# Pairing the modulation chunks in the mixed groups of a diffusion step: M M L L M M L L in place of M L M L M L M L

## The chip, the cores and the metric

The kernel runs on one core of one Trainium2 chip. The metric is the time of one execution in device microseconds (us). PE is the matrix engine, PEld its weight loads, DVE the vector engine, ACT the scalar engine, POOL the general engine, and SP the engine whose queue issues nearly all loads here.

## The reference, cut to what matters

One step of a two-layer backbone over 128 context tokens and 128 latent tokens. Layer 0 mixes tokens by attention, layer 1 by a scan, and each layer ends in an MLP. Every sub-layer is modulated by six vectors per layer, which are a product of the two conditioning vectors with a 2048 x 12288 matrix:

```python
def ada_mod(cond, w, b):
    m = jax.nn.silu(cond) @ w + b
    return jnp.split(m[:, None, :], 6, axis=-1)
...
hp = modulate(rms_norm(xp, norm_mix[i]), mp[0], mp[1])
qp, kp, vp = qkv_heads(hp, na_wqkv[j])
xp = xp + mp[5] * (jnp.square(jax.nn.relu(hp @ mlp_w1[i])) @ mlp_w2[i])
```

All is float32. There are two kinds of weight matrices: those of the products (q, k, v, output, MLP, scan), which meet 256 token columns, and the modulation matrices, which meet only two conditioning vectors.

## The kernel before, in words

**Chunks.** All weights go through four slots of one buffer, `raw`, in chunks of 1 MB (128 partitions x 4 tiles x 512 columns). Chunk number T lies in slot T % 4. SP's queue issues the loads strictly in the order of T (L351), and each waits until chunk T - 4 has left the slot.

**Product chunk (L).** A group of 512 output columns takes four product chunks, q = 0 to 3. ACT rounds a chunk to `w_hi` (L455) and DVE puts the rest into `w_lo` (L706), each in two halves (both are the function `split`, one copy for each engine); there are two such buffers, so the split of product chunk k waits until PE has read product chunk k - 2. A slot is free again once `w_lo` is written. PE then does 16 pairs of matmuls, one of 256 columns with `w_lo` (L1113) and one of 512 with `w_hi` (L1114), into four banks. After the fourth chunk ACT copies half of each bank to `U` (L502) and DVE adds the other half (L796) and finishes the group: one operation in the q, k, v and z phases, eight in the residual phases, three in the up phases of the MLP.

**Modulation chunk (M).** It needs no split. PE multiplies it as it landed: 8 matmuls with 32 weight columns each (L1096) into one bank, `MROW`, over four chunks. The slot is free once PE has read it. After the fourth, ACT copies `MROW` to `m_rows` (L491), and at the end of the group PE turns these rows into columns with four small products (L1144, called C below). PE starts C only when `m_rows` is written.

**Phases.** A phase is a run of groups. "M" phases hold only modulation chunks, "L" phases only product chunks, "LM" phases both, 4 of each a group. LM phases are q, k, v and the output product of layer 0 (4 groups each), the four up phases of layer 0's MLP (4 groups each; between them lie down phases, which are L), and z of layer 1 (8 groups): 40 groups, 160 chunks of each kind. The order inside a group is `PAT["LM"]`.

**Order on ACT in a group** (`phase`, ACT's copy): the splits of the group's product chunks but the first; the split of the *next* group's first product chunk (`split_ahead`); then the copy to `m_rows`; then the four copies to `U`. DVE has the same splits, then its additions, and at the third position of the next group the finishing and the modulation bias, ahead of that group's second split. Where the next phase follows a normalization (`after_norm`) and begins with a modulation chunk, `split_ahead` returns nothing; there `norm` splits the first product chunk early and `first_splits` says after which quarter of the normalized operand the others are split.

Of the kernel before, what the change touches and what calls it, by code (L numbers as in the profile page):

```python
# [53 lines left out]
PAT = {  # L54
    "M": [("M", q) for q in range(4)],
    "L": [("L", q) for q in range(4)],
    "LM": [(t, q) for q in range(4) for t in ("M", "L")],
}


# [51 lines left out]
def program(nc, ins, outs):  # L112
# [18 lines left out]
    def read_count(T, u):  # L131

        p = owner[T]
        return 4 * nth[T] + 4 if by_block(p, (T - p.T0) % p.m) else 4 * nth[T] + 2 * (u + 1)

    ctx = ExitStack()
    with ctx:
# [147 lines left out]
        def first_splits(p):  # L285


            if p.pat == "LM":
                return {0: ((), (2,)), 1: ((), (3, 4)), 2: ((), (5, 6)), 3: ((), (7,))}
            return {0: ((), ()), 1: ((), ()), 2: ((2,), ()), 3: ((3,), ())}  # L290

        after_norm = {1, 5, 13, 16, 18}
# [1 line left out]
        def first_l(p):  # L294
            return [t for t, _ in p.chunks].index("L") if "L" in p.pat else None
# [140 lines left out]
        def _(act):  # L436
# [8 lines left out]
            def split(T, rate, shift):  # L445

                if typ_of[T] == "M":
                    return
                n, k = CH_KT // 2 * owner[T].width, nth[T]
                for u in range(2):  # L450
                    if u == 0:
                        act.wait_ge(raw_in[T % RAW_SLOTS], 16 * (T // RAW_SLOTS + 1))
                    if k >= 2:
                        act.wait_ge(w_read, read_count(l_chunks[k - 2], u))
                    nc.scalar.activation(w_hi[:, k % 2, u * n:(u + 1) * n], raw[:, T % RAW_SLOTS, u * n:(u + 1) * n],  # L455
                                         ACT.Copy).then_inc(hi_ready, 1)

            def squares(batches):

                for t in batches:  # L460
                    nc.scalar.activation(SQ[:, 4 * t:4 * t + 4, :], X[:, 4 * t:4 * t + 4, :],
                                         ACT.Square).then_inc(sq_ready, 1)
# [47 lines left out]
            def norm_root():  # L510
                norms[0] += 1
                act.wait_ge(stat_ready, norms[0])
                act.wait_ge(init, 1)
                nc.scalar.activation(rbc[:, :], STAT[:, 0:TOK], ACT.Sqrt, scale=1.0 / D,
                                     bias=col[:, 3:4]).then_inc(rms_root, 1)

            def norm(g_done, p):

                if g_done is not None:
                    act.wait_ge(group_out, g_done)  # L520
                squares(range(3, 4) if g_done is not None else range(4))
                split(p.T0 + 1, p.m, 0)
                norm_root()
                n0 = 4 * (norms[0] - 1)
                for t in range(4):
                    act.wait_ge(scaled, n0 + t + 1)
                    nc.scalar.activation(HL[:, 4 * t:4 * t + 4, 0:TOK], SQ[:, 4 * t:4 * t + 4, :],  # L527
                                         ACT.Copy).then_inc(oper_hi, 1)
                    for c in first_splits(p)[t][0] + first_splits(p)[t][1]:
                        split(p.T0 + c, p.m, 0)  # L530
# [6 lines left out]
            phase(0)  # L537
            act.wait_ge(x_in, 8)
            norm(None, ph[1])
            phase(1)  # L540
            phase(2)
# [38 lines left out]
            phase(4, norm_next=True)  # L580
            act.wait_ge(kvout, 32)
            norm(G_END["wo"], ph[5])
            for k in range(5, 13):
                phase(k, norm_next=k == 12)
            norm(G_END["down0_3"], ph[13])
            phase(13)

# [77 lines left out]
            for t in range(8):  # L665
                act.wait_ge(y_sc, t + 1)
                dst = (HL, HID)[t // 4]
                nc.scalar.activation(dst[:, 4 * (t % 4):4 * (t % 4) + 4, 0:TOK], ROOM[:, 4 * t:4 * t + 4, :],
                                     ACT.Copy).then_inc(y_hi, 1)
                if t < 4:  # L670
                    for c in first_splits(ph[16])[t][0] + first_splits(ph[16])[t][1]:
                        split(ph[16].T0 + c, 4, 0)
# [17 lines left out]
        def _(dve):  # L690
# [3 lines left out]
            def link(i):  # L694
                dsteps[0] += 1
                i.then_inc(dve_step, 1)
                dve.wait_ge(dve_step, dsteps[0])

            def split(T, rate, shift):
                if typ_of[T] == "M":  # L700
                    return
                n, k = CH_KT // 2 * owner[T].width, nth[T]
                for u in range(2):
                    dve.wait_ge(hi_ready, 2 * k + u + 1)
                    s = slice(u * n, (u + 1) * n)
                    nc.vector.tensor_tensor(w_lo[:, k % 2, s], raw[:, T % RAW_SLOTS, s], w_hi[:, k % 2, s],  # L706
                                            ALU.subtract).then_inc(lo_ready, 1)
# [99 lines left out]
            def norm(layer, scale, shift_, gain, p=None, last=False):  # L807

                k = norms[0]
                norms[0] += 1  # L810
                if not last:
                    dve.wait_ge(mod_out, 1 + max(p.M0 + p.n for p in ph if "M" in p.pat and p.T0 < cur[0]))
                    g = gain.unsqueeze(2).to_broadcast([P, KT, 2])
                    link(nc.vector.scalar_tensor_tensor(modA[:, :, :], modv[:, layer, scale:scale + KT, :], 1.0, g,
                                                        ALU.add, ALU.mult))
                    split(p.T0 + 1, p.m, 0)
                dve.wait_ge(rms_root, k + 1)
                link(nc.vector.reciprocal(rbc[:, :], rbc[:, :]))
                r4 = rbc[:, :].unsqueeze(1).to_broadcast([P, 4, TOK])

                def lo(t):
                    dve.wait_ge(oper_hi, 4 * k + t + 1)
                    s = slice(4 * t, 4 * t + 4)
                    nc.vector.tensor_tensor(HL[:, s, TOK:2 * TOK], SQ[:, s, :], HL[:, s, 0:TOK],  # L824
                                            ALU.subtract).then_inc(oper, 1)
                for t in range(4):
                    s = slice(4 * t, 4 * t + 4)
                    if last:
                        link(nc.vector.tensor_tensor(SQ[:, s, :], X[:, s, :], r4, ALU.mult))
                        g4 = gain[:, s].unsqueeze(2).to_broadcast([P, 4, TOK])  # L830
                        nc.vector.tensor_tensor(SQ[:, s, :], SQ[:, s, :], g4, ALU.mult).then_inc(f_sc, 1)
                        continue
                    v = SQ[:, s, :].rearrange("p t (r c) -> p (t r) c", r=2)
                    for j in range(4 * t, 4 * t + 4):
                        for r in range(2):
                            c = slice(r * SEQ, (r + 1) * SEQ)
                            i = nc.vector.scalar_tensor_tensor(SQ[:, j, c], X[:, j, c], modA[:, j, r:r + 1],
                                                               rbc[:, c], ALU.mult, ALU.mult)
                    link(i)
                    b = modv[:, layer, shift_ + 4 * t:shift_ + 4 * t + 4, :].rearrange("p t r -> p (t r)") \  # L840
                        .unsqueeze(2).to_broadcast([P, 8, SEQ])
                    nc.vector.tensor_tensor(v, v, b, ALU.add).then_inc(scaled, 1)  # L842
                    before, after = first_splits(p)[t]
                    for c in before:
                        split(p.T0 + c, p.m, 0)
                    lo(t)
                    for c in after:
                        split(p.T0 + c, p.m, 0)
# [19 lines left out]
            for h in range(2):  # L868
                q = slice(64 * h, 64 * h + 64)
# [8 lines left out]
            dve.wait_ge(x_in, 8)  # L878
            cur[0] = ph[1].T0
            norm(0, KT, 0, PAR[:, 1, 96:112], ph[1])  # L880
            phase(1)
            phase(2)
# [31 lines left out]
            dve.wait_ge(kvout, 32)  # L914
            cur[0] = ph[5].T0
            norm(0, 4 * KT, 3 * KT, PAR[:, 2, 96:112], ph[5])
            for k in range(5, 13):
                phase(k)
            cur[0] = ph[13].T0
            norm(1, KT, 0, PAR[:, 1, 112:128], ph[13])  # L920
            phase(13)

# [501 lines left out]
```

## Time and profile before

| | |
|---|---|
| median of 3 runs | 3166.64 us (3164.01 to 3168.09) |
| profiled execution, its own time | 3163.15 us |
| span from its first to its last instruction | 3161.4 us |
| PE busy | 2960.7 us, 94% of the span |
| DVE busy, ACT busy | 1767.1 us (56%), 1295.7 us (41%) |
| mean granted TensorE clock | 0.964 |

The profiled execution is one of its own and not among the three runs. About 1.75 us of it lies outside the span. Times in rows are counted from the span's first instruction.

### The profile page before, as it was taken

To read this page: it belongs to the slowest core of one execution; us is meant where nothing else is said; L and a number is where in the kernel's file an instruction comes from. 1 tells how busy PE (TensorE), PEld (TensorE's weight loads), DVE (VectorE), ACT (ScalarE), POOL (GpSimd) and SP (SyncE) were. 2 spreads that over 40 slices of the span, in tenths; PEclk is the share of its full clock that TensorE was granted. 3 is DMA by queue.
4 is the path that set the end of the run, shared out by engine and by line. 5 is a ranking of instruction groups with operands and counts; after the bars stand their busy time and mean duration, and the time that the engine had idled before them with its cause. 6 is when DMAs were issued, how large, how long until landed. Compare 5 with 4: busy or idle time off the path is not lost.

```text
span 3161.4 us, 41542 instructions
## 1 busy us (share of the span) xinstructions
PE 2960.7 (94%) x17357; PEld 2407.6 (76%) x17357; DVE 1767.1 (56%) x2595; ACT 1295.7 (41%) x1832; POOL 43.9 (1%) x71
## 2 busy tenths in 40 slices
PE   5799999999999999997999999767898999999997
PEld 2477777767878778786777888666787888888886
DVE  1434436465555555556434676787656656565665
ACT  0333344333434334343434444674443444444443
POOL 2000000000000000000000000110000000000000
PEclk7899999999999999998999999888999999999998
DMA  9788883867686785863887555663454565655552
GB/s 348 286 299 302 302 305 139 304 233 267 203 301 221 248 284 187 297 236 110 296 300 270 192 178 194 179 188 105 160 185 135 182 191 174 200 182 191 180 193 80
DMA packets 378571, 697.73 MB, mean 221 GB/s; under 512 B 12192, under 2 KB 55392, under 8 KB 377360
## 3 DMA queue, kind: packets, MB, share of 16 engines
q1 hardware_dynamic: 373568, 676.38, 62.9%
q0 software_dynamic: 4816, 18.69, 1.7%
q8 instruction: 138, 2.26, 0.3%
q14 instruction: 49, 0.40, 0.0%
HBM read 686.50 MB, written 8.52 MB: 220 GB/s over the span
## 4 chain that ended last, share of the span: by engine, by line
PE 44%; DVE 5%; DMA 1%; ACT 1%; issue 1%; SPq 1%; POOL 0%; DVEq 0%; ACTq 0%; POOLq 0%
PE bank L1114 28%; PE bank L1113 13%; DMA bc_prompt<-ac_scratch 1%; PE bank L1096 1%; PE bank L1116 1%; SPq L326 1%; PE bank L1359 0%; DVE w_lo L706 0%; DVE bc_prompt L997 0%; DVE xd L963 0%; DVE bc_prompt L953 0%; DVE ROOM L1056 0%; DVE ROOM L1054 0%; DVE ea L1026 0%; DVE ROOM L972 0%
## 5 line engine op out<-in xcount | busy, mean ns | idle before, releaser
L1114 PE MATMUL bank<-HL,w_hi 128*128 128x512 f32 x4368 | 1547.3, 401 | 48.5 <-DVE HL L824 30.2
L706 DVE TENSOR_TENSOR w_lo<-raw,w_hi 128x1024 fp32r<-128x1024 f32 x872 | 1033.7, 1215 | 961.9 <-ACT w_hi L455 961.7
L455 ACT ACTIVATE w_hi<-raw 128x1024 fp32r<-128x1024 f32 x872 | 884.4, 1048 | 1239.1 <-PE bank L1114 615.9
L1113 PE MATMUL bank<-HL,w_lo 128*128 128x256 f32 x4095 | 1168.1, 285 | 19.2 <-DVE HL L824 15.1
L1114 PEld LDWEIGHTS bank<-HL,w_hi 128*128 128x128 f32 x4368 | 812.2, 190 | 251.8 <-issue 40.0
L1114 PE MATMUL bank<-HID,w_hi 128*128 128x512 f32 x2560 | 895.0, 398 | 0.0
L1113 PEld LDWEIGHTS bank<-HL,w_lo 128*128 128x128 f32 x4095 | 779.7, 190 | 125.2 <-issue 93.0
L1113 PE MATMUL bank<-HID,w_lo 128*128 128x256 f32 x2400 | 676.0, 282 | 0.0
L1114 PEld LDWEIGHTS bank<-HID,w_hi 128*128 128x128 f32 x2560 | 471.2, 188 | 107.1 <-issue 2.5
L1113 PEld LDWEIGHTS bank<-HID,w_lo 128*128 128x128 f32 x2400 | 453.6, 189 | 16.7 <-issue 10.1
L796 DVE TENSOR_TENSOR U<-bank,U 128x256 f32<-128x256 f32 x433 | 175.6, 421 | 224.6 <-ACT U L502 224.3
L502 ACT ACTIVATE U<-bank 128x256 f32<-128x256 f32 x433 | 160.1, 383 | 292.5 <-PE bank L1114 289.3
L1096 PE MATMUL bank<-raw,cond_w 128*32 128x512 f32 x1536 | 220.1, 651 | 17.5 <-DMA raw<-in_mod_w 16.8
L747 DVE SCALAR_TENSOR_TENSOR X<-U,modv,X 128x128 f32<-128x128 f32 x352 | 96.3, 349 | 0.5
L1096 PEld LDWEIGHTS bank<-raw,cond_w 128*32 128x32 f32 x1536 | 32.1, 111 | 82.4 <-DMA raw<-in_mod_w 45.2
L1116 PE MATMUL bank<-HL,w_lo 128*128 128x256 f32 x273 | 78.0, 286 | 0.0
L1144 PEld LDWEIGHTS bank<-comb,m_rows 128*128 128x128 f32 x384 | 53.1, 203 | 17.9 <-ACT m_rows L491 16.2
L491 ACT ACTIVATE m_rows<-bank 128x512 f32<-128x512 f32 x48 | 27.9, 581 | 91.1 <-PE bank L1096 91.1
L1116 PEld LDWEIGHTS bank<-HL,w_lo 128*128 128x128 f32 x273 | 53.4, 196 | 10.8
L1144 PE MATMUL bank<-comb,m_rows 128*128 128x2 f32 x384 | 49.8, 252 | 5.7 <-ACT m_rows L491 5.7
L776 DVE TENSOR_TENSOR modv<-bank,PAR 128x8 f32<-128x8 f32 x48 | 7.7, 160 | 76.2 <-PE bank L1144 76.2
L527 ACT ACTIVATE HL<-SQ 128x1024 fp32r<-128x1024 f32 x16 | 16.9, 1058 | 80.3 <-DVE SQ L842 80.3
(198 smaller groups left out, 1299.8 us busy)
## 6 DMA issues: line engine op xcount, KB each, us to landing
raw<-in_mlp_w SPq DMA_DIRECT2D x256, 1024.0 KB, 5.4
raw<-in_mod_w SPq DMA_DIRECT2D x192, 1024.0 KB, 5.1
raw<-in_ssm_w_in SPq DMA_DIRECT2D x80, 1024.0 KB, 5.2
raw<-in_na_wqkv SPq DMA_DIRECT2D x48, 1024.0 KB, 7.3
raw<-in_ssm_w_out SPq DMA_DIRECT2D x32, 1024.0 KB, 5.0
raw<-in_na_wo SPq DMA_DIRECT2D x16, 1024.0 KB, 7.4
bc_prompt<-ac_scratch SPq DMA_DIRECT2D x16, 512.0 KB, 5.7
bc_sample<-ac_scratch SPq DMA_DIRECT2D x16, 512.0 KB, 5.7
```

The costliest lines, as they stand in the source:

```text
L326: sp.dma_start(ea[64 * h:64 * h + 64, d, :, :], src).then_inc(ea_in, 16)
L455: nc.scalar.activation(w_hi[:, k % 2, u * n:(u + 1) * n], raw[:, T % RAW_SLOTS, u * n:(u + 1) * n], ACT.Copy).then_inc(hi_ready, 1)
L491: nc.scalar.activation(m_rows[:, :], MROW[:, :], ACT.Copy).then_inc(m_rows_in, 1)
L502: i = nc.scalar.activation(U[:, b, :], bank[b][:, TOK:2 * TOK], ACT.Copy)
L706: nc.vector.tensor_tensor(w_lo[:, k % 2, s], raw[:, T % RAW_SLOTS, s], w_hi[:, k % 2, s], ALU.subtract).then_inc(lo_ready, 1)
L747: i = nc.vector.scalar_tensor_tensor(xt, U[:, b, r * SEQ:(r + 1) * SEQ], gt, xt, ALU.mult, ALU.add)
L796: i = nc.vector.tensor_tensor(U[:, b, :], bank[b][:, 0:TOK], U[:, b, :], ALU.add)
L1096: i = nc.tensor.matmul(MROW[32 * kt:32 * kt + 32, :], cond_w[:, at:at + 32], raw[:, T % RAW_SLOTS, kt * CH_N:(kt + 1) * CH_N], start=q == ...
L1113: nc.tensor.matmul(bank[b][:, 0:TOK], lo, a[:, 0:TOK], start=False, stop=False)
L1114: i = nc.tensor.matmul(bank[b][:, :], hi, a, start=first, stop=last)
L1116: i = nc.tensor.matmul(bank[b][:, 0:TOK], lo, a[:, 0:TOK], start=False, stop=False)
L1144: i = nc.tensor.matmul(MCOL[:, 2 * b:2 * b + 2], m_rows[:, b * P:(b + 1) * P], comb[:, :], start=True, stop=True)
```

## The change

The pattern of the mixed groups is another one, and three places that named a position in it follow: the splits around a normalization. Nothing is computed differently, no instruction is added or removed; the order of loads on SP's queue, of chunks on PE, and of some splits on ACT and DVE differs. Position and slot of a chunk are M0 0, M1 1, L0 2, L1 3, M2 0, M3 1, L2 2, L3 3.

```diff
 PAT = {
     "M": [("M", q) for q in range(4)],
     "L": [("L", q) for q in range(4)],
-    "LM": [(t, q) for q in range(4) for t in ("M", "L")],
+    "LM": [("M", 0), ("M", 1), ("L", 0), ("L", 1), ("M", 2), ("M", 3), ("L", 2), ("L", 3)],
 }
...
             if p.pat == "LM":
-                return {0: ((), (2,)), 1: ((), (3, 4)), 2: ((), (5, 6)), 3: ((), (7,))}
+                return {0: ((), (3,)), 1: ((), ()), 2: ((), (6,)), 3: ((), (7,))}
...
                 squares(range(3, 4) if g_done is not None else range(4))
-                split(p.T0 + 1, p.m, 0)
+                split(p.T0 + (first_l(p) or 1), p.m, 0)
                 norm_root()
...
-                    split(p.T0 + 1, p.m, 0)
+                    split(p.T0 + (first_l(p) or 1), p.m, 0)
                 dve.wait_ge(rms_root, k + 1)
```

The function `first_l` gives the position of a pattern's first product chunk: 1 before, 2 after, 0 in L phases. A split of a modulation chunk does nothing, so of the old lists only positions 3, 5 and 7 (L1, L2, L3) ever acted.

## Rows read from the trace of the kernel before

**Rows 1.** The page's first part: busy us, share of the span, instructions

```profile
PE 2960.7 (94%) x17357; PEld 2407.6 (76%) x17357; DVE 1767.1 (56%) x2595; ACT 1295.7 (41%) x1832; POOL 43.9 (1%) x71
```

**Rows 2.** The chain that ended last, shares of the span by engine

```profile
PE 44%; DVE 5%; DMA 1%; ACT 1%; issue 1%; SPq 1%; POOL 0%; DVEq 0%; ACTq 0%; POOLq 0%
```

**Rows 3.** Windows (q-k-v, down phase, z): length, busy PE PEld DVE ACT POOL, clock, DMA, GB/s

```profile
156.53:464.09 307.56, 307.56 (x1841) 232.10 (x1841) 126.36 (x151) 107.33 (x142) 0.00 (x0) 1.00 0.84 299
760.65:851.22 90.57, 90.57 (x518) 78.51 (x521) 54.20 (x76) 38.12 (x47) 0.00 (x0) 1.00 0.57 189
1511.02:1720.81 209.79, 209.79 (x1258) 158.46 (x1257) 87.24 (x105) 82.28 (x107) 0.00 (x0) 1.00 0.85 298
```

**Rows 4.** Timeline of PE over one mixed group: start us, length, what

```profile
212.61 1.07 PE L1096 MATMUL bank<-raw,cond_w 128*32 128x512 f32 x8
...
226.27 1.07 PE L1096 MATMUL bank<-raw,cond_w 128*32 128x512 f32 x8
227.26 0.39 PE L1113 MATMUL bank<-HL,w_lo 128*128 128x256 f32 x1
...
233.11 1.06 PE L1096 MATMUL bank<-raw,cond_w 128*32 128x512 f32 x8
234.10 0.39 PE L1113 MATMUL bank<-HL,w_lo 128*128 128x256 f32 x1
...
239.77 0.95 PE L1144 MATMUL bank<-comb,m_rows 128*128 128x2 f32 x8
240.65 1.07 PE L1096 MATMUL bank<-raw,cond_w 128*32 128x512 f32 x8
```

**Rows 5.** Timeline of PEld, first phase (M only), four chunks already landed

```profile
26.63 0.13 PEld L1096 LDWEIGHTS bank<-raw,cond_w 128*32 128x32 f32 x4 [0.30 <-issue]
...
28.78 0.13 PEld L1096 LDWEIGHTS bank<-raw,cond_w 128*32 128x32 f32 x4 [0.30 <-issue]
```

**Rows 6.** Timeline of SP's queue in the group of rows 4

```profile
227.39 0.37 SPq L351 DMA_DIRECT2D raw<-in_mod_w  x1
227.81 0.51 SPq L351 DMA_DIRECT2D raw<-in_na_wqkv  x1
```

**Rows 7.** Timeline of ACT in the same group

```profile
235.26 2.01 ACT L455 ACTIVATE w_hi<-raw 128x1024 fp32r<-128x1024 f32 x2 [3.75 <-DMA raw<-in_na_wqkv]
237.17 0.58 ACT L491 ACTIVATE m_rows<-bank 128x512 f32<-128x512 f32 x1
```

**Rows 8.** Timelines of SP and ACT: first and last such pair of loads

```profile
141.97 0.37 SPq L351 DMA_DIRECT2D raw<-in_mod_w  x1
149.63 2.01 ACT L455 ACTIVATE w_hi<-raw 128x1024 fp32r<-128x1024 f32 x2 [0.72 <-DMA raw<-in_na_wqkv]
...
1701.59 0.37 SPq L351 DMA_DIRECT2D raw<-in_mod_w  x1
1709.22 2.01 ACT L455 ACTIVATE w_hi<-raw 128x1024 fp32r<-128x1024 f32 x2 [4.62 <-DMA raw<-in_ssm_w_in]
```

**Rows 9.** Timeline of PEld, first phase, two loads that landed in succession

```profile
50.01 0.20 PEld L1096 LDWEIGHTS bank<-raw,cond_w 128*32 128x32 f32 x8 [1.78 <-DMA raw<-in_mod_w]
52.71 0.16 PEld L1096 LDWEIGHTS bank<-raw,cond_w 128*32 128x32 f32 x8 [2.51 <-DMA raw<-in_mod_w]
```

**Rows 10.** Timelines of ACT and PE at the end of the first phase

```profile
108.02 0.60 ACT L491 ACTIVATE m_rows<-bank 128x512 f32<-128x512 f32 x1 [9.52 <-PE bank L1096]
108.67 0.49 PE L1144 MATMUL bank<-comb,m_rows 128*128 128x2 f32 x3 [0.72 <-ACT m_rows L491]
```

**Rows 11.** Timeline of DVE: a split in rows 4's group, and an up-phase group's end

```profile
236.35 2.36 DVE L706 TENSOR_TENSOR w_lo<-raw,w_hi 128x1024 fp32r<-128x1024 f32 x2 [3.40 <-ACT w_hi L455]
...
703.83 1.41 DVE L796 TENSOR_TENSOR U<-bank,U 128x256 f32<-128x256 f32 x4
...
708.48 2.35 DVE L706 TENSOR_TENSOR w_lo<-raw,w_hi 128x1024 fp32r<-128x1024 f32 x2
```

**Rows 12.** Timeline of PE: last product chunk of the q phase's first group

```profile
149.56 0.36 PE L1113 MATMUL bank<-HL,w_lo 128*128 128x256 f32 x1 [0.81 <-DVE w_lo L706]
```

## The prediction, as made before the result was known

> **What bounds the kernel now.** I read the page first: PE is busy 94% of the span, the next engine 56% [rows 1]. The chain of work that ended last agrees, PE leading it by far [rows 2] (the shares sum to little over half, so I take only the order from it). An average says nothing of the mixed phases, so the windows come next: in q, k and v, and again in z, PE is busy for the whole stretch at granted clock 1.00, while the transfers move 298 to 299 GB/s and keep the DMA engines 84 to 85% busy [rows 3]. The reader should see two things: PE is the bound, and the loads are close behind it. The timeline of one group shows PE's beat [rows 4]: group to group 240.65 - 212.61 = 28.04 us; from M2 to its product chunk 0.99; from M2 to M3 6.84; from L3 to C 5.67; from C to the next M0 0.88. The trace repeats this beat in all mixed groups but those right behind a normalization and z's first.
>
> **What the change gives on PE.** In a phase of product chunks alone 16 chunks take 90.57 us [rows 3], 5.66 each. So in the alternation a modulation chunk costs 6.84 - 5.66 = 1.18 us. Four of them back to back show a step of (28.78 - 26.63) / 5 = 0.43 us for each half [rows 5], 0.86 a chunk. The other 0.32 is paid at the border between the two kinds. Pairing leaves two visits instead of four: 2 x 0.32 = 0.64 us less a group, 27.40 in place of 28.04. Alone this would be 40 x 0.64 = 25.6 us. The lower bound for it is nothing (if the second chunk of a pair paid the border too), but rows 5 speak for the whole.
>
> The Trainium skill, TensorEngine Tiling (Array Packing), section Tiling Modes, says that a change of the tiling mode, though not of the tile, drains the engine; the modulation matmuls use 32 columns (128*32) and the products 128. Rows 4 and 5 agree with that: 0.32 us at each visit. By that rule alone the kernel would be the 25.6 us faster.
>
> **What the change moves on SP's queue.** Before, the load of the next group's first product chunk, L0', stands behind one other, M0': both wait on M2 and go out together, 1.12 us after M2 starts on PE (226.27 to 227.39; L0' 0.42 later) [rows 4, 6]. After, the queue's order is M0', M1', L0': M0' still needs M2's slot, M1' needs M3's, and L0', whose slot (L2's) is long free, stands third. So L0' lands one transfer later counted from M2, and M2 itself now stands 13.19 us before C instead of 13.50 (0.86 to M3, 0.99 or 1.00 to L2, 5.66 to L3, 5.67 to C; before 239.77 - 226.27) [rows 4].
>
> **The wait this makes.** ACT's program has the split of L0' ahead of the copy to `m_rows`, and PE's C waits for that copy. Today: split at 235.26, copy 237.17 to 237.75, C at 239.77 [rows 4, 7]: 2.02 us to spare. After, counted from M2's start:
>
> - M0' is issued at 1.12 [rows 4, 6].
> - From M0's issue to ACT's start on the second load: 149.63 - 141.97 = 7.66 and 1709.22 - 1701.59 = 7.63 for the first and the last of 141 pairs whose landing ACT awaited [rows 8]; their mean is 8.06 and the smallest 7.55. They fall into two kinds: 104 have a mean of 7.78, and 37 (with 8.2 or more) of 8.87, as if a transfer were interrupted now and then for about 1.1 us.
> - A third megabyte adds 2.70 (52.71 - 50.01) [rows 9], and half as many interruptions again: the mean excess of 8.06 - 7.78 = 0.28 becomes 0.42. Third load: 7.78 + 2.70 + 0.42 = 10.90 in the mean, 10.48 without interruption, 10.25 at the least.
> - From the split's start to the copy's start 237.17 - 235.26 = 1.91 [rows 7]; from the copy's start to C, where C does wait for it, 108.67 - 108.02 = 0.65 [rows 10].
>
> C can start at 1.12 + 10.90 + 1.91 + 0.65 = 14.58; PE would be there at 13.19. PE idles 1.39 us a group in the mean (0.97 without interruption, 0.74 at the least). The wait is never below zero, so the mean over the groups counts. Against the 0.64 gained, a group becomes 1.39 - 0.64 = 0.75 us longer.
>
> The Trainium skill, DMA: Bandwidth & Descriptors, section Bandwidth, puts a core's share of HBM at about 358 GB/s, which would be 2.93 us a megabyte as an estimate. Rows 9 show 2.70, so the measurement decides; with the page's figure the third load would come 0.23 later and the sum below would grow by 32 x 0.23 = 7 us.
>
> **Who else stands behind that wait.** On ACT, the four copies to `U` and the next split; on DVE the additions; on PE, L0' by its banks. DVE is done with L0' 1.09 + 2.36 = 3.45 us after the split's start [rows 7, 11], which is C + 0.9; the additions take 1.41 [rows 11], so all banks are free by C + 2.4, and PE needs the first at C + 0.88 + 0.86 + 1.00 = C + 2.74. Then finishing: in an up phase, the longest, 708.48 - 703.83 = 4.65 from the first addition to the split of L1' [rows 11], its first half written at C + 6.75; PE wants it at C + 2.74 + 5.66 = C + 8.40. Both are covered. L2 is the third load too, behind M2 and M3: ACT at 1.13 + 10.48 from M0's start, first half split 1.09 + 1.18 later, 13.88; PE wants it at 0.86 + 1.00 + 5.66 + 5.85 + 0.86 + 1.00 = 15.23. The cover is 1.35, or about 0.26 when one interruption falls into it. I cost that at nothing; without cover it would be some tenths a group.
>
> **How many groups.** Of the 40, six have no third load to wait for: the last of the output product (no split ahead, a normalization follows) and the last of the four up phases and of z (the next chunk is an L, first in the queue). They gain 0.64 each. The first groups of q and of the first up phase are set by DVE: L3 there waited 0.81 us for its `w_lo` behind the normalization's work [rows 12], and the moved splits (L1's 2.35 us, one quarter earlier) leave that end where it is; I take 0, with 0 to -0.6 as bounds. That leaves 32.
>
> **Sum.** 32 x 0.75 - 6 x 0.64 = 24.0 - 3.8 = +20.2 us. For the profiled execution 3163.15 + 20.2 = 3183.4. That execution lies 3.5 us below the median of the runs, so for the median 3166.64 + 20.2 = 3186.8 us. A change of 0.2% is 6.3 us, about what a measurement of this kernel can tell from none. With the least wait (0.74 in all 32) the sum is 32 x 0.10 - 3.8 = -0.6 us; with L2 late by some 0.4 in each group as well it is +33.
>
> **Rivals.**
>
> - *The border alone decides, C waits for nothing (8%).* This needs the third load on ACT within 13.19 - 1.12 - 1.91 - 0.65 = 9.51 us of M0's issue. For it speak rows 4 and 5, the gain itself being plain. Against it, two loads already take 7.55 at the least, and a third in under 2 us stands in no row. It gives 38 x 0.64 = 24 us less: 3142. This is what the Trainium skill's TensorEngine Tiling (Array Packing), section Tiling Modes, comes to when taken alone.
> - *The wait eats the gain and no more (8%).* The third load is always near its least, 10.25: 3166. For it, rows 8 begin and end with pairs near the least; against it, 37 of 141 pairs are interrupted ones.
> - *The loads take over (7%).* L2's cover breaks too, since three loads now come in one burst in each half of a group; then both halves wait, and the sum is about +33 or more: 3200 to 3210. For it speaks the cover of 0.26 under an interruption; against it, DMA engines that are idle for 15% of the time [rows 3].
>
> **How the numbers follow.** The forecast, PE waiting at C about 1.4 us in 32 groups, has 77%; its own range, by a mean wait of 1.05 to 1.75, is 3175 to 3199. The predicted time is its 3187. Slower by over 0.2%: 77 + 7, less a little for a mean wait near the bound, 83%. Within: 9%. Faster: 8%. The range from 3169 to 3200 leaves out the faster rival, part of the even case and most of the last.
>
> **What the profile after would show.** PE's modulation chunks in pairs 0.86 apart and product chunks 5.66 apart; C with an idle time before it, ended by ACT's copy to `m_rows`, some 1 to 2.5 us in 32 groups and none in the last up groups; ACT's split of L0' ended by a landing 10 to 11 us behind M0's issue; a mixed period near 28.8 us in q, k, v and z. I'd be wrong if the third load lands sooner than two loads and a step suggest, if the second chunk of a pair pays the border as well (then some 24 us more), or if another wait, of L2 or of a bank, grows in.

## The result and the profile after

The change makes the kernel slower: 3216.22 us median of 4 runs (3212.05 to 3219.18) against 3167.15 for the kernel before, also 4 runs; the ratio is 1.0161, 95% interval 1.0148 to 1.0174. That is 49 us, where 20 were forecast, and outside the range that was given. The profiled execution took 3216.88, 53.7 more than that of before, its span is 3215.1 us.

The page's first part says little, as it did before [rows 1]: PE is busy 12 us longer, and it is idle for 42 us more of the span.

```profile
PE 2972.7 (92%) x17357; PEld 2430.5 (76%) x17357; DVE 1762.3 (55%) x2595; ACT 1286.6 (40%) x1832; POOL 43.9 (1%) x71
```

The waits of PE in the stretch from 119 to 1780 us, which holds all mixed groups, name the new one. Columns: the line and what it waits for, us in total, times, the longest. Before, C (L1144) had no wait in this stretch; the other long wait stands there too (21.9 us before), and `w_lo` had 2.4 us in two waits.

```profile
PE bank L1144 <- ACT m_rows L491: 40.6, 32, 2.4
PE bank L1114 <- DVE HL L824: 20.2, 3, 8.2
...
PE bank L1113 <- DVE w_lo L706: 6.6, 11, 1.4
```

The timeline of PE over one group (start, length, what, idle time before it and its releaser), in the place of rows 4:

```profile
216.38 1.05 PE L1144 MATMUL bank<-comb,m_rows 128*128 128x2 f32 x8 [1.84 <-ACT m_rows L491]
...
230.54 1.92 PE L1096 MATMUL bank<-raw,cond_w 128*32 128x512 f32 x16
232.40 0.38 PE L1113 MATMUL bank<-HL,w_lo 128*128 128x256 f32 x1
...
244.86 1.05 PE L1144 MATMUL bank<-comb,m_rows 128*128 128x2 f32 x8 [1.10 <-ACT m_rows L491]
245.84 2.77 PE L1096 MATMUL bank<-raw,cond_w 128*32 128x512 f32 x16
...
248.54 0.80 PE L1114 MATMUL bank<-HL,w_hi 128*128 128x512 f32 x1
```

SP's queue in the same group: the loads of M0' and M1' first (one entry of two), then those of L0' and L1'.

```profile
231.67 1.23 SPq L351 DMA_DIRECT2D raw<-in_mod_w  x2
232.94 3.79 SPq L351 DMA_DIRECT2D raw<-in_na_wqkv  x2
```

And ACT, in the place of rows 7; its idle time ahead of the split has grown from 3.75 to 7.43:

```profile
242.32 2.00 ACT L455 ACTIVATE w_hi<-raw 128x1024 fp32r<-128x1024 f32 x2 [7.43 <-DMA raw<-in_na_wqkv]
244.23 0.58 ACT L491 ACTIVATE m_rows<-bank 128x512 f32<-128x512 f32 x1
```

Read together, from M2's start: 1.13 to the issue of M0', 10.65 to ACT's start on the third load, 1.91 to the copy, 0.63 to C, 14.32 in all. PE was there 1.10 earlier. Each of these terms is one of the forecast (1.12, 10.90, 1.91, 0.65), and 14.32 - 1.10 = 13.22 is its 13.19. The chain of events is the predicted one.

What was not predicted stands in the two M rows. The pair M2, M3 at 230.54 takes 1.92, the next pair, M0' and M1' behind the wait, 2.77, and the product matmul at 248.54 takes 0.80. The windows around C show why. Columns: start and end, length, busy time of PE, PEld, DVE, ACT, POOL, granted clock, DMA share, GB/s.

```profile
244.86:246.84 1.98, 1.98 (x20) 1.37 (x24) 1.98 (x5) 1.98 (x6) 0.00 (x0) 0.99 0.00 0
246.84:250.25 3.41, 3.41 (x17) 1.55 (x10) 3.29 (x5) 0.95 (x2) 0.00 (x0) 0.51 0.64 186
250.25:274.73 24.48, 23.94 (x140) 19.14 (x140) 6.17 (x6) 6.56 (x8) 0.00 (x0) 1.00 0.88 317
```

Two us behind the idle time the granted clock is about half (0.51), TensorE's lower level (1.2 in place of 2.4 GHz), though PE is busy from C on; then it is whole again. Over all of q, k and v the clock was 1.00 before [rows 3].

**Where the time went.** I take the 37 mixed groups that don't stand right behind a normalization and aren't z's first, and compare, from PE's rows, the time from M0 to C. Before, it is 27.15 in the mean. After, a group without any wait takes 26.23.

| part, in 37 groups | us |
|---|---|
| gain of the pairing, 37 x 0.917 (27.147 less 26.23) | -33.9 |
| PE idle before C, in 31 groups, 1.25 in the mean | +38.8 |
| product chunks waiting for `w_lo`, in 8 groups, at most 0.85 | +3.5 |
| what else is longer in the 15 groups that hold half clock | +26.7 |
| what else is longer in the other 22 | +4.5 |
| sum (PE's rows give 39.5) | +39.6 |

The 15 groups hold 51.2 us at half clock, counted to the next M0; if work at half clock takes twice as long, that alone is 51.2 / 2 = 25.6 us. Before, these groups hold none. The rest of the 53.7 us lies outside: 4.8 between C and the next M0 (0.98 in most groups where C waited, more in three where half clock reached C, and 0.88 in rows 4), 2.8 in the start phase, 2.5 between v's last C and the output product's first chunk, 2.4 behind z, and 1.7 in z's first group, which waits at C and holds half clock too. The start phase, the stretch behind v and that behind z differ by up to 6 us between executions whose work there is the same, and I read nothing into them.

### The profile page after: what moved, and what is told of

The parts are those of the page before. It is cut to its first block, busy times and chain, and to the rows that moved or that the text cites. A ratio compares the mean times of both kernels' runs of the same rounds, so it can differ in the third digit from the quotient of the medians.

```text
span 3215.1 us, 41542 instructions
## 1 busy us (share of the span) xinstructions
PE 2972.7 (92%) x17357; PEld 2430.5 (76%) x17357; DVE 1762.3 (55%) x2595; ACT 1286.6 (40%) x1832; POOL 43.9 (1%) x71
## 4 chain that ended last, share of the span: by engine, by line
PE 43%; DVE 5%; DMA 2%; ACT 1%; issue 1%; SPq 1%; POOL 0%; ACTq 0%; DVEq 0%; POOLq 0%
PE bank L1114 27%; PE bank L1113 13%; DMA bc_prompt<-ac_scratch 1%; PE bank L1096 1%; PE bank L1116 1%; DMA raw<-in_ssm_w_in 1%; SPq L326 1%; PE bank L1359 1%; DVE w_lo L706 0%; DVE bc_prompt L997 0%; DVE xd L963 0%; ACT w_hi L455 0%; DVE bc_prompt L953 0%; DVE ea L1026 0%; DVE SQ L837 0%
## 5 line engine op out<-in xcount | busy, mean ns | idle before, releaser
L1113 PEld LDWEIGHTS bank<-HID,w_lo 128*128 128x128 f32 x2400 | 453.5, 189 | 10.9 <-issue 4.2
L1096 PEld LDWEIGHTS bank<-raw,cond_w 128*32 128x32 f32 x1536 | 41.3, 115 | 115.3 <-issue 67.1
L1144 PEld LDWEIGHTS bank<-comb,m_rows 128*128 128x128 f32 x384 | 52.7, 211 | 67.4 <-ACT m_rows L491 67.1
L1144 PE MATMUL bank<-comb,m_rows 128*128 128x2 f32 x384 | 55.3, 266 | 46.4 <-ACT m_rows L491 46.4
```

Of the source, the lines that this page charges most:

```text
L1096: i = nc.tensor.matmul(MROW[32 * kt:32 * kt + 32, :], cond_w[:, at:at + 32], raw[:, T % RAW_SLOTS, kt * CH_N:(kt + 1) * CH_N], start=q == ...
L1113: nc.tensor.matmul(bank[b][:, 0:TOK], lo, a[:, 0:TOK], start=False, stop=False)
L1144: i = nc.tensor.matmul(MCOL[:, 2 * b:2 * b + 2], m_rows[:, b * P:(b + 1) * P], comb[:, :], start=True, stop=True)
```

## The experiments

Two theories were open at this point. **Idle and clock:** the wait of C costs its length, and on top of it the clock that falls behind it; both go if C doesn't wait. **Chunks:** the clock falls, or PE is slower, because two modulation chunks (with their 32-column tiles) now follow each other right behind C. All kernels below were timed in three rounds beside the kernel before, whose medians were 3166.86 and 3166.93. In each, line numbers are shifted by up to four.

**e1: ACT copies to `m_rows` before it splits L0'.** The changed kernel with three lines moved:

```diff
-                    nxt = split_ahead(k, rep)
-                    if nxt is not None:
-                        split(nxt, p.m, shift)
                     if "M" in p.pat:
...
                         nc.scalar.activation(m_rows[:, :], MROW[:, :], ACT.Copy).then_inc(m_rows_in, 1)
+                    nxt = split_ahead(k, rep)
+                    if nxt is not None:
+                        split(nxt, p.m, shift)
```

> The changed kernel, with ACT copying MROW to m_rows ahead of the split of the next group's first product chunk; nothing else moves. Theory A (the loss comes from C waiting for that copy, and from what the wait does to PE's clock): C idles in no group, the granted clock does not fall in the mixed phases, and the paired order shows its gain; by the changed kernel's six groups that wait for nothing (period 27.22 us against 28.04) that is some 24 to 33 us less than before, 3134 to 3143. Rival B (the loss comes from the pairs themselves or from the loads that come in bursts of three): little changes, over 3190. Rival C (the wait moves on to the next chunk's split): L0' then waits, 3160 to 3190.

Measured: 3158.68 us, 0.9969 of before (0.9959 to 0.9979). C waits nowhere, and none of the 37 groups holds half clock. But the expected 3134 to 3143 isn't reached, since the third load is as late as ever and ACT stands at it while the banks want their copies to `U`. PE's and ACT's timelines in one group:

```profile
210.75 2.00 ACT L455 ACTIVATE w_hi<-raw 128x1024 fp32r<-128x1024 f32 x2 [9.43 <-DMA raw<-in_na_wqkv]
212.66 1.18 ACT L502 ACTIVATE U<-bank 128x256 f32<-128x256 f32 x4
```
```profile
214.68 0.47 PE L1114 MATMUL bank<-HL,w_hi 128*128 128x512 f32 x1 [1.08 <-DVE U L796]
```

Product chunks wait 13.1 us in all, in 22 of the 37 groups, most of it in this chain: the copies to `U` stand behind the split, the additions behind the copies, and L0' behind its bank. That is 10.9 us in 15 of the groups, 0.73 in the mean, and at most 1.2; the other 2.2 us, in seven groups, are waits for L2's `w_lo`. So the wait has partly moved on, with somewhat over a quarter of its size, and this idle time, behind C and a pair of Ms, brought no half clock. Not all of e1's distance from e2 below is in it: of 24 us between the two profiled executions 13.1 are these waits, 3.5 are other time in the same groups, and the rest lies outside them.

**e2: L0' second in SP's queue.** The changed kernel, PE's order as there, the loads in another one, in which L2 too goes out one place earlier:

```diff
-                    for c, (typ, q) in enumerate(p.chunks):
+                    for c in ((0, 2, 1, 3, 4, 6, 5, 7) if p.pat == "LM" else range(p.m)):
+                        typ, q = p.chunks[c]
```

> The changed kernel, with SP's queue alone in another order: in each mixed group the loads go out as M0 L0 M1 L1 M2 L2 M3 L3 while PE keeps M M L L M M L L. Theory A: L0' lands second again, about 8 us behind M0's issue, ACT's copy is done some 1.4 us before PE gets to C, and the time is that of the run with the copy moved, 3134 to 3143. Rival B: the pairs or the number of loads in flight cost the time whatever the order of the queue, over 3190.

Measured: 3135.61 us, 0.9901 (0.9887 to 0.9916). SP's queue, ACT and PE in one group:

```profile
197.65 0.37 SPq L352 DMA_DIRECT2D raw<-in_mod_w  x1
198.06 0.51 SPq L352 DMA_DIRECT2D raw<-in_na_wqkv  x1
```
```profile
206.78 2.01 ACT L456 ACTIVATE w_hi<-raw 128x1024 fp32r<-128x1024 f32 x2 [7.22 <-DMA raw<-in_na_wqkv]
...
208.70 0.58 ACT L492 ACTIVATE m_rows<-bank 128x512 f32<-128x512 f32 x1
```
```profile
209.59 0.95 PE L1145 MATMUL bank<-comb,m_rows 128*128 128x2 f32 x8
```

L0' goes out 0.41 behind M0', and C has no idle time in front of it in any of the 37 groups, even in this one, where 206.78 - 197.65 = 9.13 us pass from the issue of M0' to ACT's start (an interrupted pair by the prediction's count). No group holds half clock, and groups of z follow each other at 27.11 us. The pairing itself is thus worth 31 us, once its loads come in time.

**e9: both repairs together.**

> The changed kernel with both repairs: SP's queue loads L0' second (M0 L0 M1 L1 M2 L2 M3 L3) and ACT copies MROW ahead of the split. Theory A: with the queue's order repaired, C waits nowhere and neither does anything else, so the second repair adds nothing: 3130 to 3141, the same as the run with the queue's order alone (3135.6). Rival: some of what is left in that run is still the copy behind the split, 3125 or less.

Measured: 3133.94 us, 0.9894 (0.9879 to 0.9909): e2's time. With the load in time the order on ACT makes no difference that these runs can tell.

**e6: e1's three lines moved in the kernel before.**

> The kernel before (order M L M L M L M L), with ACT copying MROW to m_rows ahead of the split of the next group's first product chunk. Theory A: C did not wait there, so a copy that comes sooner changes nothing: 3160 to 3173, and the groups keep their 28.04 us. Rival (the order on ACT is worth something by itself, so that the run of the changed kernel with the copy moved gained by that and not by ending the wait): 10 us or more below before.

Measured: 3166.35 us, 1.000 (0.9991 to 1.0009). Where the copy isn't late, its place is worth nothing; e1's gain against the changed kernel is that of the wait.

**e3 and e7: PE works while it would wait.** The changed kernel with one (e3) or two (e7) f32 matmuls of 512 columns ahead of C, in all mixed groups but a phase's last; nobody uses their result.

```diff
+                        if "L" in p.pat and s + 1 < p.n:
+                            nc.tensor.matmul(bank[4][:, :], ident[:, :], PAR[:, 0:4, :], start=True, stop=True)
                         pe.wait_ge(m_rows_in, p.M0 + 1 + s)
```

> The changed kernel, with one more matmul on PE ahead of C's wait in every mixed group but a phase's last (128 weight columns, 512 moving columns of float32, 0.85 us at full clock, its result unused). All waits stay as they are; PE only works in part of the idle time. Theory A with a clock share (of the +49 us some 25 come from stretches at half clock that follow the idle time): the granted clock falls less often in the mixed phases, and the time falls by 10 to 25 us, to 3191 to 3206. Rival: the clock plays no part and the waits are all, 3216 to 3225 (the matmul fits into the idle time of 1.27 us in most groups and costs a few us in the others).

> The changed kernel, with two matmuls of 0.85 us instead of one ahead of C's wait, so that PE is busy for 1.7 us of an idle time that was 1.25 us in the mean. If half clock behind the idle time makes some 24 us of the loss: the clock is at 1.00 in nearly all mixed groups; 31 x 1.7 = 53 us of filling and some 6 us of idle time are left in place of 39 us of idle time and 24 of half clock, so about 3212, 3205 to 3218. If the waits are all and the clock costs nothing: 3216 + 20 = 3236, over 3228.

Measured: e3 3204.9 us, 1.0122 (1.0106 to 1.0137); e7 3207.53, 1.0131 (1.0116 to 1.0147). The groups of PE's lines for the added matmuls, e3 then e7 (count, busy us, mean ns of one):

```profile
L1141 PE MATMUL bank<-PAR,ident 128*128 128x512 f32 x62 | 31.6, 592 | 0.0
```
```profile
L1142 PE MATMUL bank<-PAR,ident 128*128 128x512 f32 x124 | 58.2, 592 | 0.0
```

Each filler makes two rows, so 31 and 62 fillers. The wait of C falls from 38.8 to 19.3 and 8.9 us in the 37 groups, half clock from 51.2 us in 15 groups to 17.1 in 6 and to none. The two fillers of e7 lengthen a group without any wait from 26.23 to 27.95, by 1.72, and 28 of the 37 groups have them: 48 us more for PE to do. Only 38.8 - 8.9 = 29.9 us went from the wait, and yet the 37 groups take 7 us less than in the changed kernel, and e7 as a whole is 9 us faster (1.0131 against 1.0161 of before, the intervals just apart). So 48 - 29.9 + 7 = 25 us came back that were in no wait, about what half clock had cost by the table above. The window over most of z, first of the changed kernel, then of e7, shows it in the clock (0.95 and 1.00):

```profile
1560.00:1720.00 160.00, 151.44 (x882) 114.42 (x883) 63.43 (x80) 57.42 (x79) 0.00 (x0) 0.95 0.76 272
```
```profile
1560.00:1720.00 160.00, 158.72 (x947) 120.79 (x946) 62.52 (x79) 56.95 (x78) 0.00 (x0) 1.00 0.80 286
```

**e5 and e8: the wait without the pairing.** The kernel before, M L M L as it was, with five (e5) or four (e8) copies on ACT, of 512 columns and linked, ahead of the copy to `m_rows`; nobody reads what they write.

```diff
+                        if nxt is not None and "L" in p.pat:
+                            for _ in range(5):
+                                link(nc.scalar.activation(junk[:, :], PAR[:, 0:4, :].rearrange("p s c -> p (s c)"), ACT.Copy))
                         nc.scalar.activation(m_rows[:, :], MROW[:, :], ACT.Copy).then_inc(m_rows_in, 1)
```

> The kernel before (order M L M L M L M L), with five copies of 512 columns, whose result is unused, on ACT between the split of the next group's first product chunk and the copy to m_rows, about 0.65 us each, 3.2 us together, so that C, which has 2.0 us to spare, waits about 1.2 us in some 36 groups. If a wait of C costs only itself: 36 x 1.2 = 43 us, about 3210, and the granted clock stays at 1.00 in the mixed phases. If the idle time at C pulls the clock down whatever stands behind it: some 20 us more, 3225 to 3240. If only the pair of modulation chunks behind the idle time does that: about 3210 with the clock at 1.00.

> The kernel before with four copies on ACT ahead of the copy to m_rows instead of five, so about 0.65 us less idle time at C in each group (1.3 us less two thirds: some 0.6 to 0.7 us, 25 us in 37 groups). With five, 49 us of idle time in 37 groups came with 121 us at half clock. If the half clock follows from any idle time of PE at C: still in most groups, 3166 + 25 + 40 or more, over 3225. If it takes an idle time of about 1 us: few groups, about 3195, 3185 to 3210.

Measured: e5 3277.67 us, 1.0346 (1.0329 to 1.0363); e8 3217.29, 1.0156 (1.0139 to 1.0173). PE in one group of e5: C waits, and behind it a single modulation chunk that takes 1.94 where rows 4 have 1.07.

```profile
220.20 1.57 PE L1148 MATMUL bank<-comb,m_rows 128*128 128x2 f32 x8 [2.43 <-ACT m_rows L495]
221.70 1.94 PE L1100 MATMUL bank<-raw,cond_w 128*32 128x512 f32 x8
```

In e5's 37 groups PE idles 49.0 us before C, and 31 of them hold half clock, 120.3 us of it; they are 51.7 us longer than their idle time explains. In e8 it idles 28.6 us, in most groups 0.3 to 0.7; 11 groups hold half clock, 34.1 us, for 15.3 us of time beyond the idle time. The theory of the chunks falls: with one M behind C the clock drops as well, and more often. For e5 the direction was right and the size too small; for e8 the time lies between the two expectations. Over the changed kernel, e5 and e8 together, in all 40 mixed groups, the clock fell within 2.4 us of C's start, or already during the wait, at 52 of 63 waits of a microsecond or more (13 of 19, 30 of 32 and 9 of 12), and at none of 34 shorter ones. So it comes with long waits, and not with each: e8's 20 short waits cost little more than themselves, which is why it lies between.

## Why the prediction missed

**Right: the place and the cause of the wait.** 32 groups were forecast to wait at C for ACT's copy, and 32 do. The third load was to reach ACT 10.90 us behind M0's issue in the mean; in the 32 groups it comes 11.01 behind it, the least 10.29 (forecast 10.25). The wait was to be 1.39 in the mean, and is 40.6 / 32 = 1.27. e2 shows the cause by itself: with the load one place earlier the wait is gone.

**The step that failed: the price of the wait.** The step "Against the 0.64 gained, a group becomes 1.39 - 0.64 = 0.75 us longer" takes idle time at C to cost only its own length. The runs showed that it also brings TensorE's clock to half in the stretch behind it, in 15 of 37 groups; these are 26.7 us longer for it, more than the whole loss forecast. In before no mixed group waited at C, and the clock was 1.00 throughout these phases [rows 3]. But right behind z the same trace has one such event: PE, at full clock until then, waits 2.01 us, the granted clock is 0.50 in the 3.4 us that follow, and a product matmul takes 0.77 in place of 0.39.

```profile
1724.27 1.05 PE L1273 MATMUL bank<-tri,ROOM 128*64 128x128 f32 x8 [2.01 <-ACT ROOM L598]
...
1726.56 0.77 PE L1114 MATMUL bank<-HL,w_hi 128*128 128x512 f32 x1
```
```profile
1724.39:1727.79 3.40, 2.92 (x16) 2.42 (x17) 0.29 (x1) 1.63 (x3) 0.54 (x1) 0.50 0.28 102
```

As an estimate from these rows, 3.4 us of work at half clock lose up to 1.7 us, in 32 groups up to 54 us. That bound was missing, in the sum and among the rivals. e3 and e7 (less idle time, less half clock or none, time back though work was added) and e5 (idle time alone, half clock) show the price from both sides. The Trainium skill, TensorE: Matmul & The Clock Gate, Part 1 (The HAM clock gate), describes a gate that lets the clock fall to half by how busy TensorE has been; the traces agree on the two levels (0.50 and 1.00) and on the direction, with 1.00 in e7, whose PE had less idle time. Without this loss the profiled execution is 53.7 - 26.7 = 27 us slower, near the 20 forecast, but in part by luck: the gain is 10 us larger and the wait 4 smaller than forecast, and parts that the forecast held at nothing add some 20.

**Under-sized: the gain of the pairing.** Forecast 0.64 a group, measured 0.92, and e2 has a period of 27.11 where before has 28.04. The drain at a change of mode that the Trainium skill, TensorEngine Tiling (Array Packing), section Tiling Modes, states agrees in sign with these 0.92 us; no run here tells a drain from another cost of the border. Of the extra 0.28 most is in the second and third product chunk, where the step from one pair of matmuls to the next is 0.347 (rows of e2 below, 23 steps in 7.97 us) and not 0.354 as in 5.66 / 16. In the kernel before, only the last product chunk of a group has 0.347. What makes that step shorter isn't settled; no run was aimed at it. With the measured gain alone the forecast would have been some 10 us lower, farther from the result.

```profile
215.34 0.39 PE L1115 MATMUL bank<-HL,w_hi 128*128 128x512 f32 x1
...
223.31 0.40 PE L1115 MATMUL bank<-HL,w_hi 128*128 128x512 f32 x1
```

**Costed at nothing, small but there: L2.** Its cover of 1.35 (0.26 under an interruption) failed in 8 groups for 3.5 us in all. So the rival in which the loads take over was near in time (3200 to 3210), but not for its reason. The rival "border alone", 3142, is nearly what e2 has, once the load order is mended: its gain is real, its condition (third load within 9.51 us) wasn't met. The banks were forecast to be free by C + 2.4 for a need at C + 2.74; a cover of three tenths held in the changed kernel, and e1, which moved the split behind C, broke it.

## What to carry to other kernels

When the order of work on one engine changes, write down the order of loads anew rather than let it follow: a load that stands behind one gated by a late slot inherits that gate, and here one place in SP's queue, for L0' and L2, decides between 3216 and 3136 us. Price a wait on a saturated TensorE at more than its length, by the granted clock of the stretch behind it; where the phase at hand has no such wait, look for one elsewhere in the trace (here behind z) and put a bound on it. An order on ACT that has slack to spare (e6, e9) is worth nothing until the slack is gone; and the reverse, moving the waiting instruction, may move a part of the wait elsewhere (e1).

## What was not expected of the hardware

- The granted clock fell to about 0.5 at waits of 1.0 to 3.4 us, in nearly all cases when PE was busy again: 51.2 us in 15 of 37 groups of the changed kernel, 120.3 us in 31 of 37 of e5. Of the two waits in PE's rows above, that of 1.84 brought none and that of 1.10 did. What decides between the two isn't settled here.
- The step of the product matmuls has two levels, 0.347 and 0.354 us a pair, in steady work at clock 1.00. The kernel before has both within one group (0.354 in L1 and L2, 0.347 in L3); with the chunks in pairs L1 and L2 have 0.347 too. The cause isn't known.
